# Attention bias lines made once for all heads at the start of the program, and queries stored as two parts only

### What does this kernel compute?

```python
q = (x @ w_q).reshape(bsz, t, 2 * B_HEADS, B_HEAD_DIM)      # 16 x 64: two queries for each of 8 heads
lam_full = exp(sum(lam[0] * lam[1])) - exp(sum(lam[2] * lam[3])) + lambda_init
for blk in range(t // Q_BLOCK):                              # 8 blocks of 128 queries
    s = einsum('bqhd,bkhd->bhqk', qb, kb) * B_HEAD_DIM ** -0.5
    bias = rel_bias[_t5_bucket(k_pos[None, :] - q_pos[:, None])]   # depends on key - query alone; 32 buckets x 8 heads
    s = where(allowed, s + bias, -inf)
    p = softmax(s, axis=-1)
    attn = p[:, :, 0] - lam_full * p[:, :, 1]
    o = einsum('bhqk,bkhe->bqhe', attn, vb)
```

### What was edited?

A new phase, `BiasLines`, runs beside the norm of the first half of `x`. It makes the lines of all 8 heads with three matmuls, on 8 partitions, stores them as 8 rows, and repeats each row 128 times by a DMA from memory to memory. The heads no longer make lines. The lambda row is fetched behind the first head's window, values and queries, into another buffer. Queries are evicted once on ScalarE (high part) and once on VectorE (low part), on all 128 partitions, and stored in half the size; the store of the last block is issued after the first fetches of the heads. Each fetch of queries becomes six, which put the parts on the halves of the partitions where the scores want them.

```diff
+class BiasLines(Phase):
+    steps = 4
...
+    def load(self, sp):
+        for dst, src in ((self.one_hot, "one_hot"), (self.rel, "rel_bias")):
+            sp.do.dma_start(dst, self.k.a[src]).then_inc(*self.tables_in.mark(src))
...
+    def sync(self, sp):
+        yield
+        yield
+        yield
+        sp.wait_ge(*self.k.units.done(("line", 2)))
+        sp.do.dma_start(self.line, self.sb).then_inc(*self.stored.mark("line"))
+        sp.wait_ge(*self.stored("line"))
+        for h in range(HEADS_B):
+            sp.do.dma_start(self.lines[h], self.line[h:h + 1, :].broadcast_to([P, LINE])).then_inc(*self.spread_out.mark(h))
+        yield
+
+    def tensor(self, pe):
+        k, third = self.k, self.third
+        yield
+        yield
+        pe.wait_ge(*self.tables_in("rel_bias"))
+        for i in range(3):
+            unit = k.units.take(("line", i))
+            pe.wait_ge(*k.units.free(("line", i)))
+            pe.do.matmul(unit[0:HEADS_B, 0:third], self.rel, self.one_hot[:, i * third:(i + 1) * third], start=True, stop=True,
+                         skip_group_check=True).then_inc(*k.mm.mark(("line", i)))
+        yield
+
+    def scalar(self, ac):
+        k, third = self.k, self.third
+        yield
+        yield
+        yield
+        for i in range(3):
+            ac.wait_ge(*k.mm(("line", i)))
+            ac.do.copy(self.sb[:, i * third:(i + 1) * third], k.units.view(("line", i))[0:HEADS_B, 0:third]).then_inc(
+                *k.units.mark(("line", i)))
+        yield
@@ Begin.sync
                 k.weights.fetch(sp, 0)
+        self.lines.load(sp)
         sp.do.dma_start(k.reset, k.a["reset"]).then_inc(*k.reset_in.mark("reset"))
@@ InProj
-        self.phases = [(Begin(k), []), (a, []), (InHalf(self, 0), [b]), (InHalf(self, 1), []), (InRest(self), [])]
+        collect = [Collect(self.norm[h], lambda i, h=h: k.tile_in[h][i]("x")) for h in range(2)]
+        b = Chain(collect[1], self.norm[1])
+        self.lines = BiasLines(k, k.own + 3 * JT * T)
+        self.phases = [(Begin(k, self.lines), []), (collect[0], []), (self.norm[0], [self.lines]), (InHalf(self, 0), [b]), (InHalf(self, 1), []), (InRest(self), [])]
@@ Queries
+    def store(self, sp, n):
+        at = n % 2 * 2
+        sp.wait_ge(*self.product.read(n))
+        sp.do.dma_start(tiles(self.proj.q_store[n], T), self.k.x_t[:, at:at + 2, :]).then_inc(*self.proj.q_stored[n % 2].mark(n))
...
-            for s in range(2):
-                for w in range(2):
-                    ac.do.activation(self.place(n, s, w, PAIR[s if w == 0 else 1 - s]), self.drawn(n, s), ACT.Copy,
-                                     scale=HEAD ** -0.5).then_inc(*proj.query_high.mark((n, s, w)))
+            ac.do.activation(self.parts[n % 2][:, :, 0, :], tiles(self.product.view(n), 2 * P), ACT.Copy, scale=HEAD ** -0.5).then_inc(
+                *proj.query_high.mark(n))
...
-            for s in range(2):
-                high = self.place(n, s, 0, PAIR[s])
-                ve.wait_ge(*proj.query_high((n, s, 1)))
-                for w in range(2):
-                    ve.do.scalar_tensor_tensor(out=self.place(n, s, w, PAIR[1 - s if w == 0 else s]), in0=self.drawn(n, s),
-                                               scalar=HEAD ** -0.5, in1=high, op0=ALU.mult, op1=ALU.subtract).then_inc(
-                        *(self.product.mark(n) if s and w else proj.query_low.mark((n, s, w))))
+            ve.wait_ge(*proj.query_high(n))
+            ve.do.scalar_tensor_tensor(out=self.parts[n % 2][:, :, 1, :], in0=tiles(self.product.view(n), 2 * P), scalar=HEAD ** -0.5,
+                                       in1=self.parts[n % 2][:, :, 0, :], op0=ALU.mult, op1=ALU.subtract).then_inc(
+                *self.product.mark(n))
@@ Heads.sync
         sp.wait_ge(*self.proj.q.over())
-        for dst, src in ((self.one_hot, k.a["one_hot"]), (self.rel, k.a["rel_bias"]),
-                         (self.lam, k.a["lam"].broadcast_to([P, 4 * HEAD]))):
-            sp.do.dma_start(dst, src).then_inc(*self.bias_in.mark(src.tensor.name))
-        for h in range(HEADS_B):
-            sp.wait_ge(*k.units.done(("line", h, 2)))
-            sp.do.dma_start(self.lines[h], self.lines_sb[h % 2]).then_inc(*self.line_stored[h % 2].mark(h))
-        sp.wait_ge(*self.line_stored[0](HEADS_B - 2))
-        sp.wait_ge(*self.line_stored[1](HEADS_B - 1))
-        sp.wait_ge(*self.on_vector("nlam"))
+        sp.wait_ge(*self.bias_lines.over())
         self.fetch_head(sp, 0)
         self.fetch_queries(sp, 0)
+        sp.do.dma_start(self.lam, k.a["lam"].broadcast_to([P, 4 * HEAD])).then_inc(*self.lam_in.mark("lam"))
         self.fetch_queries(sp, 1)
         self.fetch_head(sp, 1)
+        self.proj.queries.store(sp, KT - 1)
@@ Heads.fetch_queries
-        sp.do.dma_start(self.q_at[i % 2], self.proj.q_store[h][:, pair * T:(pair + 1) * T]).then_inc(*self.q_in[i % 2].mark(i))
+        store = self.proj.q_store[h][:, pair * HALF:(pair + 1) * HALF].rearrange("p (w n) -> p w n", w=2)
+        for s in range(2):
+            own, other = PAIR[s], PAIR[1 - s]
+            sp.do.dma_start(self.q_in_f32[i % 2][own, s], store[own]).then_inc(*self.q_in[i % 2].mark((i, s, "own")))
+            for w in range(2):
+                sp.do.dma_start(self.q_in_f32[i % 2][other, s, w], store[own, 1 - w]).then_inc(*self.q_in[i % 2].mark((i, s, w)))
@@ Heads.tensor
-        pe.wait_ge(*self.bias_in(self.k.a["lam"].tensor.name))
-        for h in range(HEADS_B):
-            for i in range(3):
-                unit = k.units.take(("line", h, i))
-                pe.wait_ge(*k.units.free(("line", h, i)))
-                pe.do.matmul(unit[:, 0:third], self.rel[:, h:h + 1].broadcast_to([BUCKETS, P]),
-                             self.one_hot[:, i * third:(i + 1) * third], start=True, stop=True, skip_group_check=True).then_inc(
-                    *k.mm.mark(("line", h, i)))
```

More of the change, by code:

```diff
@@ L717, in gpsimd, with __init__, over @@
             yield
+class BiasLines(Phase):
+    steps = 4
+    def __init__(self, k, at):
+        self.k, self.third = k, LINE // 3
+        self.one_hot, self.rel = k.area(at, LINE)[0:BUCKETS, :], k.area(at + LINE, HEADS_B)[0:BUCKETS, :]
+        self.sb = k.area(at + LINE + HEADS_B, LINE)[0:HEADS_B, :]
+        self.line = k.dram("bias_line", [HEADS_B, LINE])
+        self.lines = k.dram("bias_lines", [HEADS_B, P, LINE])
+        self.tables_in, self.stored = Sig(k, "bias_tables_in", 16), Sig(k, "bias_line_stored", 16)
+        self.spread_out = Sig(k, "bias_lines_stored", 16)
+    def load(self, sp):
+        for dst, src in ((self.one_hot, "one_hot"), (self.rel, "rel_bias")):
+            sp.do.dma_start(dst, self.k.a[src]).then_inc(*self.tables_in.mark(src))
+    def over(self):
+        return self.spread_out(HEADS_B - 1)
+    def sync(self, sp):
[29 more added lines that the diff above has]
+        yield
 class Begin(Phase):
-    def __init__(self, k):
-        self.k = k
+    def __init__(self, k, lines):
+        self.k, self.lines = k, lines
     def sync(self, sp):
@@ L780, in __init__ @@
         self.rest = Product(k, "in2", blocks[KT:], lambda kk: self.norm[1].part_ready(kk))
-        a, b = (Chain(Collect(self.norm[h], lambda i, h=h: k.tile_in[h][i]("x")), self.norm[h]) for h in range(2))
-        self.phases = [(Begin(k), []), (a, []), (InHalf(self, 0), [b]), (InHalf(self, 1), []), (InRest(self), [])]
+        collect = [Collect(self.norm[h], lambda i, h=h: k.tile_in[h][i]("x")) for h in range(2)]
+        b = Chain(collect[1], self.norm[1])
+        self.lines = BiasLines(k, k.own + 3 * JT * T)
+        self.phases = [(Begin(k, self.lines), []), (collect[0], []), (self.norm[0], [self.lines]), (InHalf(self, 0), [b]), (InHalf(self, 1), []), (InRest(self), [])]
     def put(self, which, j):
@@ L878, in vector @@
             ve.wait_ge(*k.mm(("v_turned", j)))
+            ve.wait_ge(*self.proj.lines.stored("line"))
             ve.do.tensor_copy(self.proj.v_tok[:, :, j * P:(j + 1) * P], tiles(k.units.view(("v_turned", j)), P)).then_inc(
@@ L2829, in __init__ @@
         self.spilled = [Sig(k, f"spilled_attn_{h}", 16) for h in ("a", "b")]
-        self.q_store = k.dram("queries", [HEADS_B, P, 4 * T])
+        self.q_store = k.dram("queries", [HEADS_B, P, 2 * T])
         self.q_stored = [Sig(k, f"q{i}_stored", 16) for i in range(2)]
-        self.query_high, self.query_low = Sig(k, "query_high"), Sig(k, "query_low")
+        self.query_high = Sig(k, "query_high")
         self.v_stored = [Sig(k, f"v{i}_stored", 16) for i in range(2)]
         self.key_high, self.key_low = Sig(k, "key_high"), Sig(k, "key_low")
+        self.queries = Queries(self)
         self.phases = [(Keys(self, 0), [Chain(earlier[1], SpillResidual(self, 1)), SpillResidual(self, 0)]), (Keys(self, 1), []),
-                       (Values(self), []), (Queries(self), [])]
+                       (Values(self), []), (self.queries, [])]
     def key_parts(self, n, s, h):
@@ L2964, in __init__ @@
```

(48 more changed lines are left out.)

### What did one profiled run look like?

The page is one execution under the profiler, slowest core; times in us unless marked ns, Lnnn a source line. Parts: engine busy times, 40 slices in busy tenths (PEclk is TensorE's granted clock), DMA queues, the critical chain, the costliest instruction groups (busy, mean ns, idle before and its releaser), DMA issues.

```text
span 4149.0 us, 58823 instructions
## 1 busy us (share of the span) xinstructions
PE 3618.8 (87%) x25664; PEld 3006.3 (72%) x25664; DVE 1688.5 (41%) x2612; ACT 1477.6 (36%) x2442; POOL 942.3 (23%) x439
## 2 busy tenths in 40 slices
PE   6993569999969998877999999899777788999997
PEld 5883467776758888765888888678466667888885
DVE  2005434564246677655121213512377562111125
ACT  3114334455444545334221212423366433122122
POOL 3210024343400000043322213332000233222222
PEclk9995679899979999988999999899798889999998
DMA  3110022345431010031211112224422321111112
GB/s 123 61 46 8 0 76 86 112 128 157 135 109 54 33 64 33 23 127 56 66 51 46 51 48 75 86 102 155 172 92 88 111 71 66 46 51 46 51 56 86
DMA packets 135056, 316.44 MB, mean 76 GB/s; under 512 B 11504, under 2 KB 60912, under 8 KB 133648
## 3 DMA queue, kind: packets, MB, share of 16 engines
q1 hardware_dynamic: 134800, 312.69, 22.3%
HBM read 249.21 MB, written 63.44 MB: 75 GB/s over the span
## 4 chain that ended last, share of the span: by engine, by line
PE 74%; DVE 14%; ACT 8%; issue 2%; DMA 1%; POOL 1%; SPq 0%; DVEq 0%; ACTq 0%
PE psum L480 57%; PE psum L2217 5%; DVE arena_float L3245 2%; PE psum L2132 1%; PE psum L2341 1%; PE psum L3119 1%; DVE tmp L2748 1%; PE psum L3159 1%; ACT x_t L703 1%; PE psum L538 1%; DVE rena_float L523 1%; DVE x_t L666 1%; ACT arena_float L3195 1%; PE psum L1106 1%; ACT arena_float32r L412 1%
## 5 line engine op out<-in xcount | busy, mean ns | idle before, releaser
L480 PE MATMUL psum<-arena_float32r,arena_float32r 128*128 128x512 f32 x11328 | 2635.6, 395 | 108.9 <-POOL arena_float32r L419 46.0
L480 PEld LDWEIGHTS psum<-arena_float32r,arena_float32r 128*128 128x128 f32 x11328 | 2152.2, 191 | 583.7 <-POOL arena_float32r L419 49.9
L419 POOL TENSOR_TENSOR arena_float32r<-rena_float,arena_float32r 128x1024 fp32r<-128x1024 f32 x340 | 825.1, 2430 | 1677.3 <-ACT arena_float32r L412 1677.2
L412 ACT CAST arena_float32r<-rena_float 128x1024 fp32r<-128x1024 f32 x340 | 354.0, 1044 | 589.5 <-DMA rena_float<-in_w_down 298.7
L2748 DVE TENSOR_TENSOR tmp<-tmp 128x512 f32<-128x512 f32 x128 | 103.4, 839 | 508.5 <-ACT tmp L2735 508.5
L2217 PE MATMUL psum<-rena_float,rena_float 64*64 64x64 f32 x7168 | 242.6, 230 | 33.4 <-DVE rena_float L2263 19.0
L2217 PEld LDWEIGHTS psum<-rena_float,rena_float 64*64 64x64 f32 x7168 | 234.6, 145 | 45.7 <-DVE rena_float L2263 20.1
L2735 ACT ACTIVATE tmp<-psum 128x512 f32<-128x512 f32 x128 | 71.2, 595 | 467.3 <-PE psum L480 467.3
L2796 DVE TENSOR_TENSOR x_t<-x_t,psum 128x1024 f32<-128x1024 f32 (+1 forms) x64 | 61.0, 954 | 379.7 <-PE psum L480 379.7
L2316 POOL TENSOR_TENSOR rena_float<-rena_float,const 128x512 f32<-128x512 f32 x16 | 23.6, 1478 | 503.1 <-ACT rena_float L2185 503.1
L1595 DVE SCALAR_TENSOR_TENSOR rena_float<-x_t,vec,rena_float 128x511 f32<-128x511 f32 (+1 forms) x96 | 98.4, 1040 | 92.5 <-ACT rena_float L1588 92.5
(11 more groups left out here) (306 smaller groups left out, 3482.6 us busy)
## 6 DMA issues: line engine op xcount, KB each, us to landing
rena_float<-in_w_up SPq DMA_DIRECT2D x80, 512.0 KB, 3.4
rena_float<-in_w_down SPq DMA_DIRECT2D x80, 512.0 KB, 3.4
rena_float<-in_w_in SPq DMA_DIRECT2D x32, 512.0 KB, 3.5
queries<-x_t SPq DMA_DIRECT2D x8, 2048.0 KB, 6.5
ena_float<-queries SPq DMA_DIRECT2D x32, 512.0 KB, 4.0
rena_float<-in_w_kv SPq DMA_DIRECT2D x24, 512.0 KB, 3.5
x_t<-in_x_t SPq DMA_DIRECT2D x32, 256.0 KB, 6.2
rena_float<-in_w_out SPq DMA_DIRECT2D x16, 512.0 KB, 3.5
```

Source lines behind the costliest of these rows:

```text
L412: ac.do.copy(self.split(i)[0], self.whole(i)).then_inc(*self.high.mark(i))
L419: po.do.tensor_tensor(low, self.whole(i), high, ALU.subtract).then_inc(*self.low.mark(i))
L480: done = pe.do.matmul(out[:, half(h if self.h is None else n % 2)], part[:, kk, cols], x[:, kk, half(h)], start=first, stop=kk == self.kt ...
```

### What were the times without the change?

| | before |
|---|---|
| time, median of 3 runs | 4149.19 us (4147.51 to 4149.71) |
| the profiled execution: its own time, its span | 4151.07 us, 4149.0 us |
| TensorE matmul busy | 3618.8 us (87%) |
| VectorE, ScalarE, GpSimd busy | 1688.5, 1477.6, 942.3 us |
| chain that ended last: TensorE, VectorE, ScalarE, DMA | 74%, 14%, 8%, 1% |
| granted TensorE clock, 2940 to 2985 us | 0.50 |
| granted TensorE clock, 2985 to 3025 us | 0.88 |

### Did it help?

New time over old: 0.9897, so faster.

The changed kernel takes 4108.27 us (median of 4 runs, 4103.35 to 4111.98) against 4149.45 us (4147.51 to 4152.53). The ratio is 0.9897, with a 95% interval of 0.9883 to 0.9911: 41.2 us less. The profiled execution took 4109.26 us, its span 4107.5 us. TensorE's busy time fell from 3618.8 to 3591.9 us, that of VectorE and ScalarE by 28 and 35 us.

What follows compares the result with a forecast made beforehand. The prediction took the seam between last query product and first score as the bound around the change. Its terms: 4149 - 44 (seam) + 1.5 (copies) + 2 (weights) + 1 (query fetches) = 4109.5 us; predicted 4109, range 4101 to 4121.

Steps and rivals of the forecast that it cites:

- the lines leave the seam: Between last query product and first score: the bias lines, with 31.10 us of matmuls, a copy and a store, go entirely.
- The seam's gain: Last query product to first score: about 13 us would remain instead of 58, so 44 us gone.
- The eight issues ahead of the lambda row: After the last query product: SyncE issues window, values and six query pieces in about 3 us.
- the lambda row: Fetched behind window, values and query pieces before the first score; it lands in 6 to 8 us.
- the operations on it: Before the first score: VectorE and ScalarE work on the lambda row for 2.5 us more.
- The sequence: Before the first score: issues, then lambda row and its operations, with queries landing meanwhile; about 13 us in all.
- The start: Before the first products: ScalarE copies add 1.5 us and the weights' queue 2 us.
- Three copies on ScalarE's chain: In the norm before the first product: three copies of about 0.49 us each add 1.5 us.
- the 2 us for weights held up by the repeats: At the start: 4.7 MB of repeated lines share the weights' queue, costing 2 us, though it may be 8.
- The loop: In the heads: each query fetch becomes six with 1 KB pieces; mostly hidden, costing 1 us.
- one wait of 11.1 us: In the heads before the change: fetches cost TensorE 11.1 us in all, taken as the first landing alone.
- the forecast sum: Whole kernel: seam gain, start costs and heads cost together give 4109.5 us.

### Why was the prediction right, and where its terms were off?

**The main cause.** The kernel became 41.2 us faster because the stretch between the last query product and the first score fell from 58.2 to 9.5 us in the profiles, and, split in the order of steps below, 37.2 of these 48.7 us belong to the bias lines that left it. With the query part alone (single evictions, six pieces, the last store issued behind the first fetches) the stretch was 46.6 us and the kernel took 4143.57 us; with the lines, besides, made once for all heads but in the same place, it was 34.7 us; with them at the start it is 9.5 us. The first 11.5 us are not worth to the single evictions what they seem: with the lines early, the last store late and only the evictions and pieces undone, the stretch was 11.4 us. Before, SyncE waited 7.1 us for the last block's evictions to store it ahead of the tables and the first fetches. That moving this store took most of the wait away is argued from the chain of waits; no run moved it alone.

**Place, not only price.** The prediction said that the lines leave the seam (the stretch just named) altogether, which happened, and did not split the gain. With the lines made once for all heads but still in the seam, TensorE's part fell from 31.1 to 2.8 us, yet the kernel took 4132.55 us: the repeats from memory to memory took 18.2 us there. Making the lines once is worth 12.0 us of the seam, their place at the start 25.2 us.

**The seam's gain was sized at 44 us and was 48.7.** The prediction left 13 us in the seam; it was 9.5. The eight issues ahead of the lambda row, reckoned at 3 us, took 4.6; the lambda row, reckoned at 6 to 8 us to land, took 3.41 us, and the operations on it about 1.4 us where 2.5 were reckoned. Issue and landing belong together: with two fetches in place of six pieces the lambda row was issued sooner and took 6.40 us, and from the last product to its landing it was 8.2 us, where the whole change has 8.0. The sequence was as forecast: the queries landed meanwhile, and the lambda row ended last.

**The start was sized at 3.5 us and cost about 1.** Three copies on ScalarE's chain were forecast at 1.5 us and stood there with 1.11 us; the 2 us for weights held up by the repeats did not come. Across the profiles, the first product began at 36.54, 35.89 and 36.38 us with the lines at the start, and at 35.35, 35.61 and 35.20 us without: 0.9 us on the mean. At about 1142 us, long behind the repeats, the three with the lines at the start were 0.8 us later on the mean, though the profiles of each three scatter by about 2 us there. The repeats were issued from 32.2 to 37.6 us; four weight blocks had been issued before them, and the fifth was issued at 45.20 us (43.23 before).

**The loop was sized at 1 us and cost 4.3.** The step that was mis-sized read from the whole loop's one wait of 11.1 us, taken for the first landing, that slower fetches would stay hidden. (Only 6.74 of that idle time was the landing; the rest was the last line's copy and store, and issues.) The scores of the first pairs of blocks are short, and the third fetch can be issued only when the first pair is scored, so it has the least time of all. Six issues of 0.45 to 1.03 us each, with the landing behind, made TensorE wait 4.2 us there. With two fetches of the same bytes (parts on the wrong halves of the partitions) the loop was 289.9 us, as before, against 294.2. The pieces account for 3.4 of these 4.3 us; the other 0.9 came of a higher granted clock in eight matmuls behind the last head (1.00 against 0.50), which does not follow the fetches.

**What the sum owes to chance.** Before the seam the changed kernel's profile was 2.7 us late, though only about 1 us belongs to the change. From one product to the next around the recurrent layer (about 1142 to 1782 us), whose code no kernel changes, the profiles differ: 639.6 us before, 643.6 after, and 639.9, 636.6, 640.0 and 643.3 in the four others. The terms were off in both directions (the seam's gain 4.7 us too small, the start's cost 2.6 too large, the loop's cost 3.3 too small); as measured they give 4149 - 48.7 + 0.9 + 4.3 = 4105.5 us, 4 us less than the forecast sum; scatter of this size can make up the 2.8 us between that and the measured 4108.27 us. That the time came within 1 us of the forecast is in part luck and says less than the stages do.

**Left open.** Whether the query part makes the whole kernel slower is not settled by times: with it undone the kernel took 4110.90 us, with it 4108.27, with intervals that overlap. By the stages of single profiles it costs 3.5 us (303.7 against 300.2).

### What carries over to other kernels?

A table that depends on nothing computed belongs where the engines and the queue have slack, not where its consumer starts: making it cheaper in place gave 12.0 us back, moving it another 25.2. When one fetch is cut into pieces, look for the one fetch with the shortest time between release and use, not at the mean wait of the loop. Read a forecast's terms stage by stage: errors of 3 to 5 us partly cancelled here.

### What did the runs show of the hardware that was not expected?

SyncE's issues are not alike. An issue of a whole 512 KB fetch of queries took 0.32 us at the median; pieces of 64 and 128 KB on half the partitions took 0.60 us each. What makes the difference was not varied alone: in the changed kernel the issues of the windows, 512 KB on all 128 partitions, took 0.58 us at the median too, and those of the values blocks 0.33 us. In the tile view of `queries`, with durations min/median/max, the changed kernel has

```profile
L3157 SPq DMA_DIRECT2D ena_float<-queries x128: 445/597/1180, 2931.3 to 3189.8; - x128
L3155 SPq DMA_DIRECT2D ena_float<-queries x64: 444/594/752, 2930.7 to 3188.5; - x64
```

and the kernel with the query part undone has

```profile
L3163 SPq DMA_DIRECT2D ena_float<-queries x32: 319/319/567, 2928.2 to 3179.8; - x32
```

Second, the granted clock of the line matmuls. In the windows of the kernel before (us; busy and instructions of PE, PEld, DVE, ACT, POOL; granted clock, DMA share, GB/s):

```profile
2942.00:2960.00 18.00, 17.71 (x28) 9.40 (x29) 0.74 (x3) 6.21 (x13) 0.00 (x0) 0.50 0.28 114
2960.00:2973.00 13.00, 13.00 (x21) 6.37 (x20) 0.00 (x0) 4.78 (x10) 0.00 (x0) 0.50 0.40 160
```

TensorE had been idle for 15.2 us; then it was busy for 30.7 of 31 us with these matmuls on 32 rows, and the granted clock stayed at the lower level, 1.2 GHz, to the end of them.

Third, the same eight matmuls at the end of the attention, after the same 3.66 us of idle TensorE, took 1.98 us at a granted clock of 0.50 (1.2 GHz) in four of the kernels and 1.11 us at 1.00 (2.4 GHz) in the two others (the query part alone, and two fetches in place of six pieces). That is 0.9 us of difference between profiles that follows none of the edits.
